# Stick-breaking attention on TensorE: a head's values weighed behind the next head's triangle products, scores two heads ahead

**Trace summary.** One profiled execution on the slowest core, in us unless ns is written; L12 is line 12 of the kernel. 1 busy time (PEld: TensorE's weight loads), 2 busy tenths in 40 slices (PEclk: granted clock), 3 DMA queues, 4 the chain that ended last, 5 costly groups with the idle time before them and its releaser, 6 DMA issues. The chain is left out here.

```text
span 3660.3 us, 41675 instructions
## 1 busy us (share of the span) xinstructions
PE 3526.3 (96%) x15632; PEld 2777.9 (76%) x15632; DVE 1568.4 (43%) x2129; ACT 1301.1 (36%) x1806; POOL 450.4 (12%) x372
## 2 busy tenths in 40 slices
PE   9999999998899999999999899999999999999998
PEld 7787788866678886888775588886888875678885
DVE  3376433346543334333365633335333255633335
ACT  4343322234632224332333433225332333433224
POOL 0001111000111110221000022102221000022102
PEclk9999999999999999999999999999999999999999
DMA  4201233222022331333220133313333220123322
GB/s 148 81 1 35 75 98 108 93 69 69 18 81 92 103 102 60 98 97 108 80 71 18 52 96 95 117 61 93 96 97 107 77 82 18 52 86 97 113 71 75
DMA packets 78029, 292.05 MB, mean 80 GB/s; under 512 B 8656, under 2 KB 11472, under 8 KB 77648
## 3 DMA queue, kind: packets, MB, share of 16 engines
q1 hardware_dynamic: 77328, 289.31, 24.9%
q10 hardware_dynamic: 576, 1.05, 0.1%
HBM read 288.22 MB, written 2.10 MB: 79 GB/s over the span
## 5 line engine op out<-in xcount | busy, mean ns | idle before, releaser
L146 DVE TENSOR_TENSOR w_low<-w_raw,w_high 128x1024 fp32r<-128x1024 f32 (+4 forms) x513 | 673.4, 1313 | 1531.8 <-ACT w_high L141 1531.7
L180 PE MATMUL bank<-x_high,w_high 128*128 128x512 f32 x2856 | 1126.3, 394 | 48.5 <-DVEq L993 18.1
L181 PE MATMUL bank<-x_low,w_high 128*128 128x512 f32 x2856 | 1118.1, 392 | 0.0
L182 PE MATMUL bank<-x_high,w_low 128*128 128x512 f32 x2856 | 1117.9, 391 | 0.0
L141 ACT CAST w_high<-w_raw 128x1024 fp32r<-128x1024 f32 (+4 forms) x513 | 555.0, 1082 | 852.9 <-PE bank L182 844.9
L180 PEld LDWEIGHTS bank<-x_high,w_high 128*128 128x128 f32 x2856 | 539.8, 189 | 176.4 <-DVEq L991 19.0
L181 PEld LDWEIGHTS bank<-x_low,w_high 128*128 128x128 f32 x2856 | 539.8, 189 | 112.8 <-issue 2.1
L182 PEld LDWEIGHTS bank<-x_high,w_low 128*128 128x128 f32 x2856 | 539.6, 189 | 112.6
L182 PE MATMUL bank<-hidden_high,w_low 128*128 128x512 f32 x1056 | 411.5, 390 | 0.0
L181 PE MATMUL bank<-hidden_low,w_high 128*128 128x512 f32 x1056 | 411.4, 390 | 0.0
L180 PE MATMUL bank<-hidden_high,w_high 128*128 128x512 f32 x1056 | 411.4, 390 | 0.0
(11 more groups left out here) (530 smaller groups left out, 3496.7 us busy)
## 6 DMA issues: line engine op xcount, KB each, us to landing
w_raw<-in_stream SPq DMA_DIRECT2D x381, 512.0 KB, 3.5
w_raw<-in_stream SPq DMA_DIRECT2D x96, 704.0 KB, 4.1
w_raw<-in_stream SPq DMA_DIRECT2D x16, 384.0 KB, 3.1
w_raw<-in_stream SPq DMA_DIRECT2D x4, 576.0 KB, 3.7
dft_positions<-in_dft SPq DMA_DIRECT2D x2, 1024.0 KB, 4.8
w_raw<-in_stream SPq DMA_DIRECT2D x16, 128.0 KB, 2.1
out<-result SPq DMA_DIRECT2D x4, 512.0 KB, 2.7
h<-in_x ACTq DMA_DIRECT2D x4, 256.0 KB, 6.1
```

Of the source, the lines that this page charges most:

```text
L146: self.nc.vector.tensor_tensor(self.lo[:, j % 2, 0:size], self.raw[:, j % RAW_SLOTS, 0:size], self.hi[:, j % 2, 0:size].bitcast(F32), ALU. ...
L180: nc.tensor.matmul(out, lhs[0], rhs[0], start=start, stop=False)
L181: nc.tensor.matmul(out, lhs[0], rhs[1], start=False, stop=False)
L182: return nc.tensor.matmul(out, lhs[1], rhs[0], start=False, stop=stop)
```

**Timings so far.**

- time, median of 3: 3658.55 us (3655.13 to 3663.46)
- profiled execution: 3662.15 us, span 3660.3 us
- PE busy: 3526.3 us, 96%
- DVE busy: 1568.4 us, 43%
- ACT busy: 1301.1 us, 36%
- mean granted clock of PE: 0.984

**Reference program.**

```python
def stick_breaking_attention(q, k, v):
    ...
        z = jnp.einsum('bqhd,bkhd->bhqk', q[:, q0:q1], k[:, :q1]).astype(jnp.float32) * scale
        ...
        mask = kpos < qpos
        log_one_minus = jnp.where(mask, jax.nn.log_sigmoid(-z), 0.0)
        suffix = lax.cumsum(log_one_minus, axis=3, reverse=True) - log_one_minus
        log_w = jax.nn.log_sigmoid(z) + suffix
        w = jnp.where(mask, jnp.exp(log_w), 0.0)
        outs.append(jnp.einsum('bhqk,bkhd->bqhd', w.astype(v.dtype), v[:, :q1]))
```

**Patch.** On TensorE's program alone the order of the calls is another. Before, head h has the scores of head h+1, the weighing of head h-1, and then its own triangle products. After, it has its triangle products, the weighing of head h-1, and then the scores of head h+2; the scores of heads 0 and 1 are made ahead of the loop. The waits inside the three functions and the programs of the other engines are the same.

```diff
                 z(0)
+                z(1)
                 pe.wait_ge(S.minus_set, 2)
                 for h in range(HEADS):
-                    if h + 1 < HEADS:
-                        z(h + 1)
+                    less_r(h)
                     if h:
                         weigh(h - 1)
-                    less_r(h)
+                    if h + 2 < HEADS:
+                        z(h + 2)
                 weigh(HEADS - 1)
```

**Effect.** The kernel now needs 0.67% more time.

The kernel takes 3684.35 us after the change (3684.19 to 3689.96), against 3660.76 us before in the same comparison. The ratio is 1.0067 (95% interval 1.0055 to 1.0079): slower by 0.67%, which is about 24.5 us.

What follows compares the result with a forecast made beforehand. The stage was taken as bound by a ring of heads through TensorE, ScalarE and VectorE. Copy 10.8 us, end 1.7 us and lower-clock weighing 2 us sum to 14.5 us more: 3673 us, range 3664 to 3684.

Steps and rivals of the forecast that it cites:

- the side: Whole kernel: slower, at a chance of 0.87, against 0.04 for faster and 0.09 for within 0.2%.
- Scores and weighing are hidden at full clock: TensorE: 2.42 us each, run while ScalarE and VectorE hold the ring; moving them takes next to nothing from it.
- The copy comes onto the ring: VectorE: copy waits for weighing, so next softplus starts 4.30 us behind triangle products instead of 2.50; 10.8 us for six heads.
- The end: TensorE, last head: its weighing waits 2.42 us behind that of the head before, 0.69 us waited anyhow; 1.7 us more.
- The clock: TensorE: weighing at lower clock takes 4.12 us, now on the ring; 1.7 us more per head hit, 2 us added.
- The other side: Clock-lowered heads gain from the vanished wait for ScalarE and the copy finds unseen slack: 3656 us; faster had 0.04.

**Why the prediction was wrong: the side was right, the clock was not.**

The measured time is 3684.35 us, slower by about 24.5 us; forecast were 3673 us, slower by 14.5 us, with a range up to 3684 us. All of it lies in one stage, from the first triangle product (these subtract the suffix sums of the softplus from the scores) to the first product of the next projection: 103.22 us, where it was 78.55 us. The main cause is two things that the new order does together. A head's copy on VectorE now waits for the weighing (the products of weights and values), which stands behind the triangle products, and holds up the next softplus. And while TensorE works on the triangle products its clock falls to the lower of its two levels, 1.2 GHz (a granted clock of 0.50). Filling TensorE's wait with products that nobody reads took 14.9 us off the stage. Giving VectorE an older head to copy took 13.8 us off it. With both, the kernel took 3661.57 us, a ratio of 1.0000 (0.9990 to 1.0009) to the kernel before.

- **Scores and weighing are hidden at full clock, so the new order costs nothing by itself: right with the clock held.** The kernel with an older head to copy and the wait filled shows it: its stage is 79.55 us, 1.0 us longer than before. Without the filling the same kernel took 3669.91 us (ratio 1.0018), so the order is not free when the clock is left to itself.
- **The copy comes onto the ring (the round of triangle products, logarithm, softplus and its split in which each head waits for the one before): right, and near in size.** Forecast were 1.80 us for each of six heads, 10.8 us. In the trace the softplus starts 3.91 to 4.35 us behind the triangle products where it started at 2.50 us, 9.5 us for the six heads. With the wait filled and the copy left as it was, the stage was 9.80 us longer than before, most of it the copy's. The Trainium skill, page "TensorE: Matmul & The Clock Gate", section "Architectural detail: the array is 16× 32×32, not 1× 128×128", calls VectorE's queue a strict first-in, first-out one. The trace agrees: the copy waits 6.97 us for its weighing, and the softplus, for which ScalarE began the logarithm at 955.44, follows only after the copy and the split, at 957.41.
- **The end: right, and near in size.** The last weighing was to stand behind that of the head before, for which 1.7 us were forecast; from the last triangle products to the next projection it is 6.34 us instead of 4.96 us, 1.4 us more.
- **The clock: the step that failed.** It was taken as a term of the weighing, 1.7 us for one head or a little more, 2 us in all, and no loss was put down for the triangle products. But each weighing after the change takes 2.3 to 2.6 us, where it is 2.42 us at full clock. The loss is in the triangle products: 33.87 us for heads 1 to 6 instead of 19.61 us, 14.3 us, and 1.4 us more in heads 0 and 7; 1.8 us came back because two weighings at the lower clock no longer held up a head. The sum with these sizes is 9.5 + 1.4 + 14.3 + 1.4 - 1.8 = 24.8 us, beside 24.67 us in the trace. The forecast had a sign of it at hand: in the kernel before, the last head has no scores ahead of it, waits 2.91 us, and takes 4.86 us for its triangle products instead of 3.27 us. The stretches view before, with the weighing and the wait, then these products at a clock of 0.65:

```profile
975.00:980.40 5.40, 2.42 (x8) 1.44 (x8) 3.50 (x8) 4.06 (x6) 1.81 (x4) 1.00 0.00 0
980.42:985.28 4.86, 4.85 (x24) 4.58 (x24) 2.64 (x5) 0.98 (x2) 0.00 (x0) 0.65 0.02 3
```

- **The other side, 3656 us, if heads at the lower clock gained and the copy found slack: did not come.** The two heads whose weighing took 4.12 us before did gain, but 1.8 us in all, and the copy found little slack: 9.5 us of the 10.8 us forecast for it came.

The Trainium skill, page "TensorE: Matmul & The Clock Gate", section "HAM oscillation — how this bites in real kernels", tells of a kernel whose waits inside a loop put TensorE back to half clock in every round. The trace of the changed kernel agrees: the granted clock is 0.50 in the triangle products of one head and of the next (5.91 and 5.92 us), and 0.94 over the weighing, the scores and the wait between them. There the wait was for a transfer; here it is 2.9 to 3.1 us, for VectorE.

Why the clock falls in the new order is only partly settled. That TensorE's wait is needed for it is shown by the filling: with it the triangle products of heads 1 to 6 took 3.27 to 3.28 us each, while head 7, whose wait of 5.46 us was not filled, took 5.91 us. The length of the wait alone is not the reason. In the old order, with the copy of an older head put on the ring, TensorE waited 1.5 to 2.0 us ahead of the triangle products of five heads, and three of them kept 3.28 us. In the new order with an older head to copy it waited 1.1 to 1.5 us in five heads, and none did. What differs is that the wait stands directly behind the scores, which use 64 of the 128 rows, and in one piece, where the old order had a wait, the scores, the weighing on 128 rows, and a wait. With the scores on 128 rows (other scores are computed then) three of these five heads kept 3.28 us, at waits of 1.66 us (3665.15 us, ratio 1.0007, 0.9998 to 1.0017). This fits with a part of the rows in it, but does not show it. Each of these counts is from one execution, and the ratio without that edit, 1.0018 (1.0008 to 1.0027), has an interval that overlaps. In the execution with 128 rows the heads that lost the clock and those that kept it alternate, so when the wait falls, and what clock the head before had, may decide as well; no run separates these.

**What to carry to other kernels.**

When work moves behind other work on one engine, look up who takes its result, and where that taker stands in its own program: a short copy that used to find its input ready can hold up everything behind it. Where a move gathers TensorE's waits into one, price the products behind the wait at half clock as well as at full clock, from a head or a round of the same trace that already waits that long. Before giving up such an order, try the taker one round later and the wait filled with products that nobody reads: here the two together won back all of the loss, though nothing beyond it.

**What was not expected of the hardware.**

A wait of 1.1 to 1.5 us behind 2.4 us of products on 64 rows was followed in all five heads by triangle products of 4.8 to 5.9 us (a clock of 0.65 and 0.50 in the two stretches shown), while waits of 1.5 to 2.0 us behind a weighing on 128 rows were followed by 3.28 us, at full clock, in three of five. With the 64 rows made 128, and nothing else changed in the instructions' number or columns, three of the five heads took 3.28 us too. These are counts of one execution each, and the cause of the difference is open. The fall also comes late in the changed kernel: over the wait of 2.86 us the granted clock was still 0.84, and it was 0.50 over the 5.91 us of work behind it, so that it was the work that paid.
